# Hybrid pooling and attention block on eight cores: separate row buffers, and another order of transfers and row work at the start

**Profile.** One profiled execution on the slowest core, in us unless ns is written; L12 is line 12 of the kernel. 1 busy time (PEld: TensorE's weight loads), 2 busy tenths in 40 slices (PEclk: granted clock), 3 DMA queues, 4 the chain that ended last, 5 costly groups with the idle time before them and its releaser, 6 DMA issues.

```text
span 3020.9 us, 40851 instructions; the slowest of 8 cores (2998.8 to 3020.9 us)
## 1 busy us (share of the span) xinstructions
PE 2779.6 (92%) x16084; PEld 1370.5 (45%) x16084; DVE 928.5 (31%) x1574; ACT 724.7 (24%) x1232; POOL 145.0 (5%) x268
## 2 busy tenths in 40 slices
PE   1479998999999999999999999788999999999995
PEld 1234445677644444444444444334444444444442
DVE  1134574222233115115114104442133133033136
ACT  2140566788724100000000002124000000000012
POOL 0000231000000000000000000000000000000000
PEclk9599999999999999999999999899999999999998
DMA  7954205454583344344334334843444444443443
GB/s 163 216 134 72 48 1 114 85 110 89 102 192 70 56 76 84 70 73 88 70 71 87 72 70 85 206 121 56 71 85 75 70 86 72 74 86 68 77 86 131
DMA packets 33020, 276.70 MB, mean 92 GB/s; under 512 B 4288, under 2 KB 4544, under 8 KB 4800
## 3 DMA queue, kind: packets, MB, share of 16 engines
q0 software_dynamic: 24192, 217.23, 40.4%
q1 hardware_dynamic: 8640, 56.86, 5.5%
HBM read 474.52 MB, written 16.78 MB: 163 GB/s over the span
## 4 chain that ended last, share of the span: by engine, by line
PE 87%; DMA 8%; DVE 2%; ACT 1%; issue 1%; another core or an unknown queue 0%; SPq 0%; DVEq 0%; ACTq 0%; POOL 0%; POOLq 0%
PE ps L863 40%; PE ps L916 20%; PE ps L417 9%; PE ps L819 5%; PE ps L721 4%; PE ps L707 4%; DMA arena<-x 3%; DMA out<-arena 2%; DMA arena<-wo 1%; PE ps L337 1%; ACT arena L373 1%; PE ps L388 1%; PE ps L682 1%; DVE arena L923 1%; PE ps L323 1%
## 5 line engine op out<-in xcount | busy, mean ns | idle before, releaser
L863 PE MATMUL ps<-arena 128*128 128x512 bf16 x5632 | 1227.0, 381 | 14.0 <-DMA arena<-wgu 5.8
L863 PEld LDWEIGHTS ps<-arena 128*128 128x128 bf16 x5632 | 552.9, 98 | 685.9 <-issue 28.1
L916 PE MATMUL ps<-arena 128*128 128x512 bf16 x2816 | 609.1, 379 | 0.0
L867 ACT ACTIVATE arena<-ps 128x512 f32<-128x512 f32 x176 | 105.0, 597 | 1551.2 <-PE ps L863 1551.2
L868 DVE TENSOR_TENSOR arena<-ps,arena 128x512 bf16<-128x512 f32 x176 | 121.8, 692 | 1097.7 <-PE ps L863 1089.3
L916 PEld LDWEIGHTS ps<-arena 128*128 128x128 bf16 x2816 | 275.5, 98 | 332.3
L417 PE MATMUL ps<-arena 128*128 128x512 bf16 x1312 | 308.4, 392 | 20.7 <-DVE arena L405 14.6
L799 DVE TENSOR_TENSOR arena<-ps,arena 128x512 f32<-128x512 f32 x320 | 221.3, 691 | 321.4 <-PE ps L916 233.2
L710 ACT ACTIVATE arena<-ps 128x1024 bf16<-128x1024 f32 x288 | 282.1, 1022 | 78.1 <-PE ps L707 75.1
L819 PE MATMUL ps<-arena 128*128 128x512 bf16 x1024 | 232.9, 390 | 34.2 <-DVE arena L799 25.6
L800 DVE TENSOR_TENSOR arena<-arena 128x512 f32<-128x512 f32 x320 | 221.6, 693 | 75.9 <-DMA arena<-x 43.3
(11 more groups left out here) (77 smaller groups left out, 988.4 us busy)
## 6 DMA issues: line engine op xcount, KB each, us to landing
arena<-wgu POOLq DMA_DIRECT2D x88, 1024.0 KB, 8.8
arena<-wada POOLq DMA_DIRECT2D x24, 2048.0 KB, 15.8
arena<-wd POOLq DMA_DIRECT2D x32, 1408.0 KB, 9.7
arena<-x SPq DMA_DIRECT2D x32, 1024.0 KB, 12.9
arena<-wo POOLq DMA_DIRECT2D x16, 1024.0 KB, 8.7
out<-arena SPq DMA_DIRECT2D x16, 1024.0 KB, 6.4
arena<-win POOLq DMA_DIRECT2D x5, 2048.0 KB, 19.2
arena<-ctx SPq DMA_DIRECT2D x2, 1024.0 KB, 12.2
```

The source lines that it names most:

```text
L863: s.op("pe", [lambda e, kc=kc, g_=g_, b=b: e.matmul(bank(b), lhsT=w4[:, g_, kc, :], rhs=cat_ap(kc, *cr), start=(kc == 0), stop=(kc == 15)) ...
L867: s.op("act", lambda e: e.activation(out=sgb.ap, in_=bank(gb_), func=AF.Silu), reads=[ps(gb_)], writes=[sgb.k()])
L916: s.op("pe", [lambda e, fl=fl, t=t, w3=w3: e.matmul(bank(t), lhsT=actT.ap[:, fl, t * 128:(t + 1) * 128], rhs=w3[:, fl, :], start=(fl == 0) ...
```

**Old kernel.**

- time, median of 3 runs: 3018.44 us
- profiled execution: its time / span of its slowest core: 3022.5 us / 3020.9 us
- spans of the eight cores: 2998.8 to 3020.9 us
- PE busy: 2779.6 us (92%)
- DVE, ACT, POOL busy: 928.5, 724.7, 145.0 us
- DMA moved (written): 276.70 MB
- median from issue to landing over the whole span: 2 MB `wada`, 1 MB x: 15.8, 12.9 us

**Computes.**

```python
mod = silu(c) @ w_ada + b_ada                 # six parts: shift, scale, gate for mixer and FFN
hx = rmsnorm(x) * (1 + sc_m) + sh_m           # the context in the same way, with c_ctx
pool, q, k, v = split(hx @ w_in)              # 1024, 1024, 256, 256 columns
q, k = rope(rmsnorm_heads(q)), rope(rmsnorm_heads(k))
attn = softmax(q @ k_all.T / sqrt(128)) @ v_all   # 8 query heads, 2 KV heads, 2304 keys
pool = group_linear(window_mean(pool) - pool) * pool_scale
x = x + g_m * (concat(pool, attn) @ w_out)
h = rmsnorm(x) * (1 + sc_f) + sh_f
x = x + g_f * ((silu(h @ w_gate) * (h @ w_up)) @ w_down)   # inner width 5632
out = rmsnorm(x)
```

**Change tried.** The turned rows lie in four buffers of four blocks, `HX[0]` to `HX[3]`, in place of one buffer. Each of the four scale chunks has a slot of its own, two of them in `HX[2]` and `HX[3]`. The first transfers are issued in another order: x blocks 0 to 3 and scale chunk 4, then projection chunk 0; scale chunks 5 to 7 wait until x block 3 has landed, x blocks 4 to 7 until scale chunk 5 has, and projection chunk 1 until x block 15 has. The rope table is loaded later. The row work of the x blocks, the scaling of projection chunk 1, the shift chunks and the modulation are put at other tile steps. The loop of attention steps becomes a function; four of its calls are made in the four last rounds of the query pipeline, with the PSUM banks of the tiles rotated by four, and the loads of the first two late `wada` chunks, the bands and the pool weights are issued inside that pipeline.

```diff
-        hxT = buf(O_OV, [128, 16, T], BF16)
+        HX = [buf(O_OV + g * 16384, [128, 16, 512], BF16) for g in range(4)]
...
-        o = O_OV
-        wring2 = [buf(o + i * 16384, [128, 16, 512], BF16) for i in range(2)]; o += 32768
+        wring2 = [buf(HX[i].off, [128, 16, 512], BF16) for i in range(2)]
+        o = HX[2].off
         bands = buf(o, [128, 20, 128], BF16); o += 5120
         scbc = buf(o, [128, 16, 128], BF16); o += 4096
         poolw = buf(o, [128, 4, 2, 256], BF16); o += 4096
+        assert o <= HX[2].end
+        o = HX[3].off
         pooled = [buf(o + i * 2048, [128, 2, 512], BF16) for i in range(2)]; o += 4096
         E = [buf(o + i * 2048, [128, 1024], BF16) for i in range(4)]; o += 8192
         osb = [buf(o + i * 1024, [128, 512], BF16) for i in range(2)]; o += 2048
-        assert o <= hxT.end
+        assert o <= HX[3].end
...
-        def win_load(n, sl):
-            s.dma("pool", wring[sl].ap, win_d[n], "g_w%d" % sl, writes=[wring[sl].k()])
-
-        def wada_load(ch, dst, group):
-            s.dma("pool", dst.ap, wada_d[ch], group, writes=[dst.k()])
+        def win_load(n, sl, after=()):
+            s.dma("pool", wring[sl].ap, win_d[n], "g_w%d" % sl, reads=after, writes=[wring[sl].k()])
+
+        def wada_load(ch, dst, group, after=()):
+            s.dma("pool", dst.ap, wada_d[ch], group, reads=after, writes=[dst.k()])
...
-        def inproj(slot, src, t, b, kcs=range(16)):
+        def inproj(slot, t, b, kcs=range(16), ctx=False):
+            src, t = (hxc, t) if ctx else (HX[t // 4], t % 4)
...
-        ascale = [wring[1], ashift[0]]
-        win_load(0, 0)
-        for c in range(2):
-            wada_load(4 + c, ascale[c], "g_a%d" % c)
+        ascale = [wring[1], HX[2], HX[3], ashift[0]]
         for k in range(4):
             x_load(k)
+        wada_load(4, ascale[0], "g_a0")
+        win_load(0, 0)
+        for c in range(1, 4):
+            wada_load(4 + c, ascale[c], "g_a%d" % c, after=[xt[3].k()])
         s.dma("sp", gqk[:, 0, :], gqk_d[0].partition_broadcast(128), "g_sm0", writes=["gq"])
         s.dma("sp", gqk[:, 1, :], gqk_d[1].partition_broadcast(128), "g_sm1", writes=["gk"])
-        s.dma("sp", rope.ap, rope_d, "g_rope", writes=[rope.k()])
         s.dma("sp", pfix, pfix_d, "g_pfix", writes=["pfix"])
         for k in range(4):
             x_rows(k)
+        for k in range(4, 8):
+            x_load(k, after=[ascale[1].k()])
         for jp in range(8):
             x_turn(0, jp)
         for c in range(4):
-            for piece in wada_pieces(4 + c, ascale[c % 2], 7):
+            for piece in wada_pieces(4 + c, ascale[c], 7):
                 piece()
-            if c < 2:
-                wada_load(6 + c, ascale[c], "g_a%d" % c)
-            if c == 2:
-                for k in range(4, 8):
-                    x_load(k, after=[("mod", 6)])
             for a in range(2):
                 s.op("dve", lambda e, a=a, c=c: e.scalar_tensor_tensor(out=ABv[:, a, 4 * c:4 * c + 4], in0=modsb[:, 16 + 4 * c:20 + 4 * c, a], scalar=1.0, in1=vecs[:, 4 * c:4 * c + 4],
                                                                        op0=ALU.add, op1=ALU.mult),
                      reads=[("mod", 4 + c), "vecs"], writes=[("AB%d" % a, c)])
             scale_win(wring[0], range(4 * c, 4 * c + 4))
             for t in range(4):
-                inproj(wring[0], hxT, t, t, range(4 * c, 4 * c + 4))
+                inproj(wring[0], t, t, range(4 * c, 4 * c + 4))
+        for k in range(4, 8):
+            x_rows(k)
+            x_load(k + 4)
...
-        win_load(1, 1)
-        wada_load(0, ashift[0], "g_a1")
-        for t in range(4):
-            u_out(0, t, t)
-            x_turn(1, 2 * t)
-            x_turn(1, 2 * t + 1)
-        for g in range(1, 4):
-            for k in range(4 * g + 4, min(4 * g + 8, 16)):
+        for t in range(16):
+            g, tt = t // 4, t % 4
+            if g > 0:
+                if tt == 0:
+                    for c in range(4):
+                        inproj(wring[0], t, t % 4, range(4 * c, 4 * c + 4))
+                else:
+                    inproj(wring[0], t, t % 4)
+            u_out(0, t, t % 4)
+            if g < 3:
+                x_turn(g + 1, 2 * tt)
+                x_turn(g + 1, 2 * tt + 1)
+            if g < 2:
+                k = 8 + t
                 x_rows(k)
                 if k + 4 < 16:
                     x_load(k + 4)
-            if g == 2:
+                if k == 11:
+                    win_load(1, 1, after=[xt[3].k()])
+            if t == 8:
+                for k in (16, 17):
+                    x_load(k)
+                s.dma("sp", rope.ap, rope_d, "g_rope", writes=[rope.k()])
+                wada_load(0, ashift[0], "g_a3")
+            if t == 12:
+                x_rows(16)
+                x_rows(17)
                 wada_load(1, ashift[1], "g_a2")
-            for tt in range(4):
-                t = 4 * g + tt
-                inproj(wring[0], hxT, t, t % 4)
-                u_out(0, t, t % 4)
-                if g < 3:
-                    x_turn(g + 1, 2 * tt)
-                    x_turn(g + 1, 2 * tt + 1)
-                if t == 12:
-                    shift_chunk(0)
-                    wada_load(2, ashift[0], "g_a1")
-            if g == 2:
-                x_load(16)
-                x_load(17)
             if g == 3:
-                for k in (16, 17):
-                    x_rows(k)
-        win_load(4, 0)
-        scale_win(wring[1], range(16))
+                scale_win(wring[1], range(4 * tt, 4 * tt + 4))
         for t in range(16):
-            inproj(wring[1], hxT, t, t % 4)
+            if t == 0:
+                for c in range(4):
+                    inproj(wring[1], t, t % 4, range(4 * c, 4 * c + 4))
+            else:
+                inproj(wring[1], t, t % 4)
             u_out(1, t, t % 4)
-            if t == 0:
-                shift_chunk(1)
-                wada_load(3, ashift[1], "g_a2")
-            if t == 3:
-                shift_chunk(2)
-            if t == 7:
-                shift_chunk(3)
-                modulate(0)
-                modulate(1)
-                s.op("dve", lambda e: e.memset(V.ap[:, :, :, 128:130], 1.0), writes=[V.k()])
             if t < 8:
                 x_turn(4, t)
+            if t in (1, 3, 6, 9):
+                c = (1, 3, 6, 9).index(t)
+                shift_chunk(c)
+                if c < 2:
+                    wada_load(2 + c, ashift[c], "g_a%d" % (3 - c))
+                if c == 1:
+                    win_load(4, 0)
+            if t == 9:
+                s.op("dve", lambda e: e.memset(V.ap[:, :, :, 128:130], 1.0), writes=[V.k()])
+                modulate(0)
+            if t == 10:
+                modulate(4)
             if t == 11:
+                modulate(1)
+            if t == 13:
                 modulate(2)
         modulate(3)
-        modulate(4)
         win_load(2, 1)
...
-            inproj(wring[slots[wn]], hxc if kind == "c" else hxT, t, n % 6)
+            inproj(wring[slots[wn]], t, (n + 4) % 6, ctx=(kind == "c"))
...
-        emit_qk(0)
-        for si in range(len(steps) + 1):
+        at_si = {"i": -1}
+
+        def attention_step():
+            si = at_si["i"]
...
+                if n in (NI - 11, NI - 7):
+                    ring2_load()
+                if n == NI - 3:
+                    s.dma("pool", poolw.ap, pw_d, "g_pw", writes=[poolw.k()])
+                    s.dma("pool", bands.ap, cmat_d[:, 1:21, :], "g_bands", writes=[bands.k()])
+                    s.op("dve", lambda e: e.tensor_copy(out=scbc.ap, in_=sc2[:, :, 0:1].to_broadcast([128, 16, 128])), reads=["sc2a"], writes=[scbc.k()])
...
+            if n >= NI:
+                attention_step()
+
+        s.dma("sp", GB.ap[:, 0, :], brow_d[0].partition_broadcast(128), "g_sm0", writes=[GB.k(0)])
+        s.dma("sp", GB.ap[:, 1, :], brow_d[1].partition_broadcast(128), "g_sm1", writes=[GB.k(1)])
+        s.dma("sp", GB.ap[:, 2, :], fn_d.partition_broadcast(128), "g_sm0", writes=[GB.k(2)])
+        while at_si["i"] <= len(steps):
+            attention_step()
...
```

More of the change, by code:

```diff
@@ L393, in x_turn @@
             if g < 4:
-                dst, dk = hxT.ap[:, j2[0]:j2[1], g * 512:(g + 1) * 512], hxT.k(j2, (g * 512, (g + 1) * 512))
+                dst, dk = HX[g].ap[:, j2[0]:j2[1], :], HX[g].k(j2)
             else:
@@ L411, in modulate @@
             for j in range(16):
-                v, vk = (hxT.ap[:, j, g * 512:(g + 1) * 512], hxT.k(j, (g * 512, (g + 1) * 512))) if g < 4 else (hxc.ap[:, j, :], hxc.k(j))
+                h_ = HX[g] if g < 4 else hxc
+                v, vk = h_.ap[:, j, :], h_.k(j)
                 s.op("dve", lambda e, j=j, v=v: e.tensor_scalar(out=v, in0=v, scalar1=ABv[:, a, j:j + 1], scalar2=modsb[:, j, a:a + 1], op0=ALU.mult, op1=ALU.add),
                      reads=[vk, ("AB%d" % a, j // 4), ("mod", j // 4)], writes=[vk])
-        def inproj(slot, src, t, b, kcs=range(16)):
```

(53 more changed lines are left out.)

**Predicted.** Up to about 311 us the kernel was taken as bound by what is fetched and in which order, not TensorE. Gains of 40, 10, 13 and 8 sum to 71 us, less about 4, giving 2951 us, range 2928 to 2988.

**After the run.** The kernel now needs 1.6% less time.

The changed kernel takes 2969.1 us (median of 4 runs; the lowest 2964.0), the kernel before 3017.4 us: a ratio of 0.9839, interval 0.9817 to 0.9861. That is 48 us less; 67 had been forecast, with a range of 2928 to 2988. The outcome given the best chance, faster by over 2%, did not come: 1.6% is within the 2% that had been given 0.37.

A forecast was written before the change was run, and what follows sets the result against it.

The forecast's parts named there:

- The second group of x blocks 40 us earlier: Wait for x blocks 4 to 7: 18.9 MB ahead at 187 GB/s take about 101 us, against 140.4; some 40 us earlier.
- The slots for the scale chunks: Own slots for the four scale chunks, before the second x group: the forecast's sum has no term for them.
- Spreading the row work, 10 us: Third window: spreading rows over tiles takes four-row ScalarE bursts out of PE's way; 10 of 22 us idle counted.
- The modulation of the turned rows, 13 us: Before the first key tile: chain off PE from 295.7 to 310.9 us; separate buffers save some 13 of these 15.
- The drain of the query pipeline, 8 us: Drain, PE busy 5.2 of 14 us, 12.45 us bands transfer: earlier loads and attention steps save about 8 us.
- About 4 us off for late shift chunks: Deduction of about 4 us from the gains for waits on later shift chunks, whose transfers fall closer together.
- The way to a slower kernel, three held-back chunks at 47 us each: Held-back scale chunks come singly, each waiting 47.17 us: second group near 204 us, kernel about 3050; slower by over 2%: 0.04.

**Why the time fell, and by less than forecast.**

The main cause of the 48 us is the order in which the first transfers are issued, and the gates that they wait at. With that order put alone into the kernel before, and no other part of the change, the kernel took 2985.7 and 2986.6 us by 3018.0 to 3023.5, some 33 us less. Of these, 25 us come from three transfers alone (2 MB of projection weights, 2 MB of a shift chunk and the 1 MB rope table), moved from beside or ahead of the x blocks to behind them: 2997.7 us by 3022.8. The rest comes with x blocks 0 to 3 ahead of the other weights (the first turning starts at 50.5 us instead of 62.8), and with x blocks 4 to 7 no longer waiting until a scale chunk has been used: from 63 to 93 us the DMA engines had been busy 69% at 102 GB/s, and are now 98% at 192 GB/s.

Point by point, as the forecast put it:

- *The second group of x blocks 40 us earlier: right.* The forecast let all bytes up to that group (18.9 MB) come at the 187 GB/s of the first window. The wait for x blocks 4 to 7 ends 38.8 us earlier in the changed kernel (101.6 by 140.4 us, at 190 GB/s up to then), and the first projection tile of that group starts 35.9 us earlier; with the order alone it was 39.6. One rate for all bytes was partly luck, as the last section shows. The plan had blocks 4 to 7 wait for scale chunk 5; block 7 in fact waited for chunk 7 (issued at 94.4 us), because the held chunks declare the buffer that it goes into as read. Without that wait, in the kernel with two slots, the last block landed no earlier (103.1 us).
- *The slots for the scale chunks:* the sum gave them nothing, and rightly: with two slots instead of four the changed kernel took 2968.7 us by 2969.1.
- *Spreading the row work, 10 us: about right.* Normalising x blocks 8 to 15 one per tile, and not four at once, was to spare PE waits. With the bursts put back the changed kernel took 8 us more (2976.6 by 2968.7 of the two-slot kernel, which ran beside it). PE loses twice 8.4 us to the bursts; but spread rows get in the way of the turnings ahead of them, which costs 5.1 us, and some of what is won is waited away for the context.
- *The modulation of the turned rows, 13 us: wrong, it had about 1 us to give.* This is the step of the sum that failed. The chain of the kernel before left PE from 295.7 to 310.9 us, and the forecast took these 15 us for idle time of PE. They were not: PE was working on key tiles whose inputs were ready, and waited 1.07 us. The row of that window shows it (kernel before; busy us of PE first):

```profile
296.00:311.00 15.00, 13.93 (x67) 6.28 (x66) 13.18 (x41) 3.13 (x11) 5.05 (x11) 1.00 0.83 141
```

  The chain that ended last ran through VectorE because the next turning waited for it; that PE had other work meanwhile is not on the chain.
- *The drain of the query pipeline, 8 us: half of it.* From the start of the last query tile to the first output projection the kernel before took 375.1 us and the changed one 370.8: 4.3 us. PE's waits in the drain fall from 9.5 us (2.8, 2.2, 1.7 and 2.8) to 4.8: it still waits 2.2 and 2.6 us for the last two turnings, and the exponential's table load (1.28 us) and activations now stand among the copies of those turnings on ScalarE. The drain was not undone alone, so this is from the traces: the stretch took 375.0 to 376.3 us in the three kernels with the old drain, 370.0 to 373.4 in the four with the new one.
- *About 4 us off for late shift chunks:* the shift chunks were there in time. The wait came elsewhere, for the context blocks. In the changed kernel they are issued at 137 and 149 us, beside three weight chunks, and the second lands at 175.9 us. VectorE works through its list in order, and the scaling of the second projection chunk stands behind the context's rows: VectorE was idle for 13.8 us up to 178.4 us with the scaling's data there, and PE stood still for 11.4 us over data that this chunk did not need. With the context rows moved behind the scaling, the kernel took 2956.6 us (middle of three), 12 to 15 us less than the changed one. The kernel before had a wait of 8.2 us at that place, made of the context's rows and the scaling in one block, so against it the wait costs 3 us; but it ate what the earlier scaling was to bring.
- *The way to a slower kernel, three held-back chunks at 47 us each, did not come about.* PE waited 6.3 and 5.8 us for two of them; they were issued together at 45 us, and the DMA engines were 98% busy from 63 to 93 us.

So 36 us up to the first projection tile of the second group, about 12 more up to the last query tile (48.0 earlier there), 4.3 in the drain, and about 1 behind it make the 53 us between the two profiled executions. By the times it is 48 us. Of the 48.0 us at the last query tile, the order alone brings 37.1 (437.1 by 474.3) and the spread rows 5.4 (431.7 with bursts by 426.3). The other 5.4 go with the separate buffers, the spread scaling and the new places of the shift chunks and the modulation, none of which was tried alone. Of the 19 us by which the forecast was too large, some 12 are the modulation's.

On the context the Trainium skill has a rule that bears ("DMA: Bandwidth & Descriptors", section "Queues, rings and completion order"): each of the DMA engines takes turns, packet by packet, between the queues that have work for it. The traces agree that the queues share the engines, though not how finely they take turns: the 1 MB context transfers took 24.8 us (median) with three weight chunks queued on the other queue, 12.2 us in the kernel before with one, and the x blocks issued from 90 us on, mostly alone, 7.7 us.

**What to carry to other kernels.**

In a stretch that is bound by transfers, write down the bytes that stand ahead of each first use, and look at the DMA share in short windows: here both 5 MB that were not needed yet and a hole of ten microseconds behind needless gates lay in windows that read 88 to 91% busy. Time that the chain spends off the engine that limits is not idle time of that engine; read its busy time in that window before counting it as a gain. When work for a late transfer is put into an in-order engine's list, everything behind it waits for that transfer too, so it belongs behind the work that does not need it.

**What the runs showed of the hardware.**

Loads of x, which keep their type, ran at 292 GB/s with the DMA engines 86% busy (103 to 131 us of the changed kernel's slowest core, with all eight cores running). Weights, read as fp32 and written as bf16 (with x blocks beside them), ran at 201 GB/s at 99% (62 to 95 us), counted in bytes written (over the span the page counts 474.52 MB read from HBM for 276.70 MB moved):

```profile
62.00:95.00 33.00, 16.62 (x189) 8.56 (x188) 3.08 (x14) 2.23 (x4) 0.00 (x0) 0.71 0.99 201
```

```profile
103.00:131.00 28.00, 18.31 (x144) 11.14 (x144) 14.91 (x26) 20.74 (x29) 0.47 (x1) 0.88 0.86 292
```

The queues of the whole changed kernel show it apart, GpSimd's with the weights and SyncE's with what keeps its type (packets, MB written, share of the engines' time in 2967.5 us):

```profile
q0 software_dynamic: 24192, 217.23, 42.4%
q1 hardware_dynamic: 8640, 56.86, 5.7%
```

While busy, the first moved 173 GB/s as written and the second 336. Counted in bytes read, twice as many for the weights, the first comes to 345 GB/s, so an fp32 megabyte read costs about the same on either. So a megabyte of such weights, counted as written, costs about twice the DMA engines' time of a megabyte of x, which a sum by one rate for all bytes does not see; here it came out right because both kinds were mixed in the window that gave the rate and in those that it was used for.
